# A two-layer hybrid decoder step: retention's sample states dealt out anew, and cross attention's sample values multiplied in fp32 without halves

### What is the reference?

```python
# retention (layer 0), H = 4 heads, Dk = 256, Dv = 512; for a sample the state s0 is an input
att = jnp.einsum('bthd,bshd->btsh', qc, kc) * decay
y = jnp.einsum('btsh,bshe->bthe', att, vc) + jnp.einsum('bthd,bhde->bthe', qc, s) * inner[:, :, None]
s = s * carry_decay[:, None, None] + jnp.einsum('bshd,sh,bshe->bhde', kc, tail, vc)
...
r = jax.nn.silu(rg) * group_rms(r.reshape(bsz, l, RET_V), RET_HEADS)
return jnp.concatenate([y, r], axis=-1) @ w_out, conv_buf, ssm_h, ret_s

# cross attention (both layers), 4 heads of 256 over 256 memory tokens; for a sample k and v are caches
q = (h @ w_q).reshape(bsz, l, X_HEADS, X_HEAD_DIM)
s = jnp.einsum('blhd,bmhd->bhlm', q, k) * (X_HEAD_DIM ** -0.5)
p = jax.nn.softmax(s, axis=-1)
o = jnp.einsum('bhlm,bmhd->blhd', p, v).reshape(bsz, l, D_MODEL)
return o @ w_o
```

### Which lines change?

The 32 retention states are dealt to other slots: the old rule used every slot from 3 to 28, six of them with two items (3, 7, 11, 16, 20, 24). The new one puts one item into each of the slots 3 to 15, and one or two into each of 16 to 29, two in 17, 20, 23, 26 and 29. In cross attention the halves `vh`, `vl`, `pmh`, `pml` and the stage `SplitV` go; TensorE multiplies `pm` and `vc` in fp32. Two value buffers (four samples) stand in place of one, the second in the place of half the key buffers, filled once 12 key blocks are used; the values of samples 0 to 2 are multiplied behind chunk 2, of 3 to 5 behind chunk 3, of 6 and 7 behind the `Linear`.

```diff
             ret_at[2] = [RetStart()]
-            slot = lambda i: 3 + i * 26 // N_RET
+            slots = list(range(3, 16)) + [c for c in range(16, 30) for _ in range(1 + (c % 3 == 2))]
+            slot = lambda i: slots[i]
             for i in range(N_RET):
                 ret_at[slot(i)].append(RetItem(i))
...
-                vh=place("vh", [P, 2, 2, D], F32R, at=R + 65792), vl=place("vl", [P, 2, 2, D], F32R, at=R),
-                pm=place("pm", [P, 8, 64], at=R + 92160), pml=place("pml", [P, 8, 64], F32R, at=R + 92160),
-                pmh=place("pmh", [P, 8, 64], F32R, at=R + 94208),  sc=place("sc", [P, 2, 32], at=R + 86272),
+                pm=place("pm", [P, 8, 64], at=R + 92160), sc=place("sc", [P, 2, 32], at=R + 86272),
...
-                 vc=place("vc", [P, 2, 2, D], at=R))
+                vc=[place(f"vc{i}", [P, 2, 2, D], at=R + at) for i, at in enumerate((0, 65792))])
...
-            def load_v(e, u):
-                e.dma_start(B.vc[:, u // 2 % 2, u % 2, :], A["cache_mem_v"][layer, u // 2, (u % 2) * P:(u % 2 + 1) * P].rearrange("p h d -> p (h d)")).then_inc(vc_in[u % 4], 16)
+            def load_v(e, b):
+                for m_ in range(2):
+                    e.dma_start(B.vc[b // 2 % 2][:, b % 2, m_, :],
+                                A["cache_mem_v"][layer, b, m_ * P:(m_ + 1) * P].rearrange("p h d -> p (h d)")).then_inc(vc_in[b % 4], 16)
...
                     mem_split(e)
-                    for u in range(4):
-                        load_v(e, u)
+                    for b in range(2):
+                        load_v(e, b)
...
                     e.tensor_copy(B.pm[:, :, 0:64:9].rearrange("p (m h) b -> p m h b", m=2),
                                   B.pTs[:, :].rearrange("p (m b h) -> p m h b", m=2, b=NS)).then_inc(X["pm"], 1)
-                    e.wait_ge(X["pmh"], lc + 1)
-                    e.tensor_tensor(B.pml[:, :, :], B.pm[:, :, :], B.pmh[:, :, :].bitcast(F32), ALU.subtract).then_inc(X["pml"], 1)
-
-                def act(S, e):
-                    e.wait_ge(X["pm"], 2 * lc + 2)
-                    nc.scalar.activation(B.pmh[:, :, :], B.pm[:, :, :], ACT.Copy).then_inc(X["pmh"], 1)
-
-            class SplitV(Stage):
+
+            class LaterV(Stage):
+                def pool(S, e):
+                    e.wait_ge(X["kused"], 2 * NS * lc + 12)
+                    for b in (2, 3):
+                        load_v(e, b)
+
+            class SampleValues(Stage):
                 def __init__(S, b):
                     S.b = b
-                def act(S, e):
+                def pool(S, e):
                     b = S.b
-                    if b < 2:
-                        e.wait_ge(X["kused"], 2 * NS * (lc + 1))
-                    for m_ in range(2):
-                        e.wait_ge(vc_in[2 * (b % 2) + m_], 16 * (4 * lc + b // 2 + 1))
-                        if b >= 2:
-                            e.wait_ge(X["spv"], 2 * (NS * lc + b - 2) + m_ + 1)
-                        nc.scalar.activation(B.vh[:, b % 2, m_, :], B.vc[:, b % 2, m_, :], ACT.Copy).then_inc(X["vh"], 1)
-
-                def dve(S, e):
-                    b = S.b
-                    for m_ in range(2):
-                        e.wait_ge(X["vh"], 2 * (NS * lc + b) + m_ + 1)
-                        e.tensor_tensor(B.vl[:, b % 2, m_, :], B.vc[:, b % 2, m_, :], B.vh[:, b % 2, m_, :].bitcast(F32),
-                                        ALU.subtract).then_inc(X["vl"], 1)
-
-            class SampleValues(Stage):
-                def __init__(S, b):
-                    S.b = b
-                def pool(S, e):
-                    for u in (2 * S.b, 2 * S.b + 1):
-                        if u + 4 < 2 * NS:
-                            e.wait_ge(X["spv"], 2 * NS * lc + u + 1)
-                            load_v(e, u + 4)
+                    if b + 4 < NS:
+                        e.wait_ge(X["spv"], NS * lc + b + 1)
+                        load_v(e, b + 4)
                 def pe(S, e):
                     b = S.b
                     if b == 0:
-                        e.wait_ge(X["pml"], lc + 1)
+                        e.wait_ge(X["pm"], 2 * lc + 2)
+                    e.wait_ge(vc_in[b % 4], 32 * (2 * lc + b // 4 + 1))
                     for m_ in range(2):
-                        e.wait_ge(X["vl"], 2 * (NS * lc + b) + m_ + 1)
                         for h in range(XH):
                             o = psum[0:NS, 4 + h // 2, (h % 2) * XD:(h % 2 + 1) * XD]
-                            ph, pl = B.pmh[:, m_ * XH + h, b * 8:b * 8 + 8], B.pml[:, m_ * XH + h, b * 8:b * 8 + 8]
-                            vh, vl = B.vh[:, b % 2, m_, h * XD:(h + 1) * XD], B.vl[:, b % 2, m_, h * XD:(h + 1) * XD]
-
-                            e.matmul(o, ph, vh, start=b == 0 and m_ == 0 and h % 2 == 0, stop=False)
-                            e.matmul(o, ph, vl, start=False, stop=False)
-                            m = e.matmul(o, pl, vh, start=False, stop=b == NS - 1 and m_ == 1 and h % 2 == 1)
-                        m.then_inc(X["spv"], 1)
+                            m = e.matmul(o, B.pm[:, m_ * XH + h, b * 8:b * 8 + 8], B.vc[b // 2 % 2][:, b % 2, m_, h * XD:(h + 1) * XD],
+                                         start=b == 0 and m_ == 0 and h % 2 == 0, stop=b == NS - 1 and m_ == 1 and h % 2 == 1)
+                    m.then_inc(X["spv"], 1)
...
-            SV, SP = [SampleValues(b) for b in range(NS)], [SplitV(b) for b in range(NS)]
+            SV = [SampleValues(b) for b in range(NS)]
             Linear(W, 4, KD, 2, by_cols(W, D), (B.mh, B.ml), dve=v_out, cols=256, turned=True, early=True,
-                   hooks={0: [SampleSoftmax()] + k_turn, 1: SP[0:2] + prob_turn + [MaskProbs()] + SV[0:2],
-                          2: SP[2:4] + SV[2:4], 3: SP[4:6] + SV[4:6]})
+                   hooks={0: [LaterV(), SampleSoftmax()] + k_turn, 1: prob_turn + [MaskProbs()], 2: SV[0:3], 3: SV[3:6]})
...
-            for b in (6, 7):
-                stages.extend([SP[b], SV[b]])
+            stages.extend(SV[6:8])
```

More of the change, by code:

```diff
@@ L1804, in build @@
         X = {n: sem_of("x_" + n) for n in ("mem_in", "score", "nmax", "exp", "prob", "pv", "oh", "ol", "qb", "kused", "smax", "sexp", "sprob",
-                                           "spv", "soh", "sol", "qh", "ql", "vh", "vl", "pm", "pmh", "pml", "ost", "spo")}
+                                           "spv", "soh", "sol", "qh", "ql", "pm", "ost", "spo")}
         KR = 8
@@ L2006, in pool @@
                 def pool(S, e):
-                    for u in (2 * S.b, 2 * S.b + 1):
-                        if u + 4 < 2 * NS:
-                            e.wait_ge(X["spv"], 2 * NS * lc + u + 1)
-                            load_v(e, u + 4)
+                    b = S.b
+                    if b + 4 < NS:
+                        e.wait_ge(X["spv"], NS * lc + b + 1)
+                        load_v(e, b + 4)
                 def pe(S, e):
@@ L2014, in pe @@
                     if b == 0:
-                        e.wait_ge(X["pml"], lc + 1)
+                        e.wait_ge(X["pm"], 2 * lc + 2)
+                    e.wait_ge(vc_in[b % 4], 32 * (2 * lc + b // 4 + 1))
                     for m_ in range(2):
-                        e.wait_ge(X["vl"], 2 * (NS * lc + b) + m_ + 1)
                         for h in range(XH):
                             o = psum[0:NS, 4 + h // 2, (h % 2) * XD:(h % 2 + 1) * XD]
-                            ph, pl = B.pmh[:, m_ * XH + h, b * 8:b * 8 + 8], B.pml[:, m_ * XH + h, b * 8:b * 8 + 8]
-                            vh, vl = B.vh[:, b % 2, m_, h * XD:(h + 1) * XD], B.vl[:, b % 2, m_, h * XD:(h + 1) * XD]
-                            e.matmul(o, ph, vh, start=b == 0 and m_ == 0 and h % 2 == 0, stop=False)
-                            e.matmul(o, ph, vl, start=False, stop=False)
-                            m = e.matmul(o, pl, vh, start=False, stop=b == NS - 1 and m_ == 1 and h % 2 == 1)
-                        m.then_inc(X["spv"], 1)
+                            m = e.matmul(o, B.pm[:, m_ * XH + h, b * 8:b * 8 + 8], B.vc[b // 2 % 2][:, b % 2, m_, h * XD:(h + 1) * XD],
+                                         start=b == 0 and m_ == 0 and h % 2 == 0, stop=b == NS - 1 and m_ == 1 and h % 2 == 1)
+                    m.then_inc(X["spv"], 1)
             class SampleRows(Stage):
                 def dve(S, e):
-                    e.wait_ge(X["spv"], 2 * NS * (lc + 1))
+                    e.wait_ge(X["spv"], NS * (lc + 1))
                     e.tensor_copy(B.ost[:, :, :], psum[0:NS, 4:6, :]).then_inc(X["ost"], 1)
```

### Where does the old version spend its time?

One profiled execution on the slowest core, in us unless ns is written; L12 is line 12 of the kernel. 1 busy time (PEld: TensorE's weight loads), 2 busy tenths in 40 slices (PEclk: granted clock), 3 DMA queues, 4 the chain that ended last, 5 costly groups with the idle time before them and its releaser, 6 DMA issues. The chain is left out here.

```text
span 2137.1 us, 34753 instructions
## 1 busy us (share of the span) xinstructions
PE 1899.1 (89%) x13685; PEld 1723.2 (81%) x13685; DVE 1339.4 (63%) x2344; ACT 869.0 (41%) x1134; POOL 204.6 (10%) x291
## 2 busy tenths in 40 slices
PE   6999895998987689988899999999878698899996
PEld 5999895897764346977699999999857697679996
DVE  4665595687875665468566656665543577557654
ACT  4333354245655443342344334334313542434332
POOL 0001100100110011110110010002010020110011
PEclk9999898899999899998999999999975798899998
DMA  6656852334975478575546567656514276626652
GB/s 181 177 162 185 158 173 76 119 99 132 279 240 163 137 227 281 172 261 178 197 124 185 164 176 197 177 166 197 173 21 151 90 245 209 222 62 179 186 157 88
DMA packets 462781, 361.49 MB, mean 169 GB/s; under 512 B 12297, under 2 KB 435493, under 8 KB 462629
## 3 DMA queue, kind: packets, MB, share of 16 engines
q1 hardware_dynamic: 409056, 254.35, 40.4%
q0 software_dynamic: 20192, 71.95, 11.1%
q10 hardware_dynamic: 33424, 33.70, 4.7%
HBM read 321.49 MB, written 38.66 MB: 169 GB/s over the span
## 5 line engine op out<-in xcount | busy, mean ns | idle before, releaser
L214 DVE TENSOR_TENSOR wlo<-raw,whi 128x2048 fp32r<-128x2048 f32 (+2 forms) x262 | 558.6, 2132 | 279.6 <-ACT whi L208 278.9
L255 PE MATMUL psum<-xnh,whi 128*128 128x264 f32 x2328 | 679.4, 292 | 8.0 <-DVE cols L929 7.6
L256 PE MATMUL psum<-xnl,whi 128*128 128x264 f32 x2328 | 669.4, 288 | 0.0
L257 PE MATMUL psum<-xnh,wlo 128*128 128x264 f32 x2328 | 668.3, 287 | 0.0
L208 ACT ACTIVATE whi<-raw 128x2048 fp32r<-128x2048 f32 (+2 forms) x262 | 463.5, 1770 | 167.3 <-DMA raw<-in_w_ffn_out 75.3
L255 PEld LDWEIGHTS psum<-xnh,whi 128*128 128x128 f32 x2328 | 449.6, 193 | 28.7 <-issue 19.4
L256 PEld LDWEIGHTS psum<-xnl,whi 128*128 128x128 f32 x2328 | 449.4, 193 | 0.5
L257 PEld LDWEIGHTS psum<-xnh,wlo 128*128 128x128 f32 x2328 | 446.4, 192 | 0.0
L255 PE MATMUL psum<-Hh,whi 128*128 128x264 f32 x704 | 200.5, 285 | 0.0
L257 PE MATMUL psum<-Hh,wlo 128*128 128x264 f32 x704 | 200.0, 284 | 0.0
L256 PE MATMUL psum<-Hl,whi 128*128 128x264 f32 x704 | 199.1, 283 | 0.0
(11 more groups left out here) (502 smaller groups left out, 3258.6 us busy)
## 6 DMA issues: line engine op xcount, KB each, us to landing
raw<-in_w_ffn_in SPq DMA_DIRECT2D x176, 512.0 KB, 4.8
raw<-in_w_in_ab SPq DMA_DIRECT2D x88, 512.0 KB, 4.5
raw<-in_w_ffn_out SPq DMA_DIRECT2D x64, 384.0 KB, 3.9
raw<-in_w_ffn_out SPq DMA_DIRECT2D x64, 320.0 KB, 3.2
sb<-in_state_ret POOLq DMA_DIRECT2D x32, 512.0 KB, 4.9
out<-sb ACTq DMA_DIRECT2D x32, 512.0 KB, 3.5
raw<-in_w_out_ab SPq DMA_DIRECT2D x32, 512.0 KB, 5.0
kc<-in_cache_mem_k POOLq DMA_DIRECT2D x32, 512.0 KB, 6.4
```

Of the source, the lines that this page charges most:

```text
L214: nc.vector.tensor_tensor(wlo[:, c % SLOTS, 0:m], raw[:, c % SLOTS, 0:m], whi[:, c % SLOTS, 0:m].bitcast(F32), ALU.subtract).then_inc(lo_d ...
L255: e.matmul(out, a, hi[:, kk, 0:S.cols], start=first, stop=False)
L256: e.matmul(out, a, lo[:, kk, 0:S.cols], start=False, stop=False)
L257: m = e.matmul(out, b, hi[:, kk, 0:S.cols], start=False, stop=final)
```

### What were the times without the change?

| what | value |
|---|---|
| median of 3 runs | 2137.05 us (2133.16 to 2140.55) |
| the profiled execution's own time | 2139.05 us |
| its span | 2137.1 us |
| mean granted TensorE clock | 0.928 |
| TensorE matmul busy | 1899.1 us, 89% |
| VectorE busy | 1339.4 us, 63% |
| ScalarE busy | 869.0 us, 41% |
| GpSimd busy | 204.6 us, 10% |
| HBM traffic over the span | 169 GB/s |

### What did the forecast say?

TensorE (89% busy) was taken to bound the kernel; 11 us from cross attention, 2 us from retention and 4 us for the clock behind removed waits sum to 17 us saved: 2120 us, between 2108 and 2133.

### What happened to the run time?

The edit hardly moved the run time (-0.28%).

| | before | after |
|---|---|---|
| median, 20 runs of each, side by side | 2133.47 us | 2129.40 us |
| ratio of after to before, 95% interval | | 0.9972 (0.9963 to 0.9981), about 6 us less |
| the profiled execution's own time | 2139.05 us | 2129.77 us |
| its span | 2137.1 us | 2128.0 us |
| mean granted TensorE clock | 0.928 | 0.927 |

The kernel became about 6 us faster (4 to 8 us by the interval); 17 us were forecast, and 2129.4 us lies inside the forecast range. The two medians alone differ by 4.1 us; the ratio compares runs made side by side and is used here. The profiled execution of before is slower than 19 of the 20 timed ones, so its 9 us to the one of after are not all the change's: identical code ahead of the retention states took 630.05 us up to the first of them before and 631.54 us after.

What follows compares the result with a forecast made beforehand.

Steps and rivals of the forecast that it cites:

- the last pair also ends one slot ahead of the rows' turn, 2 us: Retention, ahead of the turn that transposes the sample rows: the last two states ending one slot before it cost 2 us.
- The clock behind cross attention's removed waits: Cross attention: with the waits before the sample values removed, TensorE gets a higher clock, 4 us saved.
- The gain under g: Retention: dealing states singly takes 4 us of wait and 2 us of clock off each of two places, 12 us saved.
- The pairs' price under y: Retention: new pairs under y wait 1.28 us each, the one behind the last four applied rows about 5 us.
- Cross attention's waits and product: Cross attention's sample values: 17 of 18.6 us of waits go, fp32 products add 12 us, 6 us return; net 11 saved.
- The fp32 product's extra price: Cross attention's sample values: each of 128 fp32 products takes about 0.10 us more than three half products, 12 us.

### Why the forecast of 17 us became 6 us

The measured outcome is the sum of two effects that were measured alone: cross attention without halves makes the kernel 0.50% (10.7 us) faster, and the new deal of retention's states makes it 0.22% (4.7 us) slower. Forecast were 15 us and 2 us of gain. So cross attention's direction was right and its size too high, and the new deal went the other way: of the 11 us that are missing, 6.7 are the new deal's and 4.3 cross attention's. The main cause of the deal's loss, and the largest single error of the forecast, is one place: two of the 32 states now stand directly ahead of the turn, in which TensorE transposes the rows that all states have produced; TensorE waits there for 4.92 us.

**The step that failed** is the one that priced this place: "the last pair also ends one slot ahead of the rows' turn, 2 us". It costs 6.9 us by the trace and about 9 by the times. With nothing but the last two states put there (cross attention changed, all other states in their old slots) the kernel took 9.2 us more (0.43% by the ratios; about 5 to 14 us by their intervals). With the last state half a chunk earlier, and six pairs spread in front of it, the whole change took 9.4 us less; some 2.6 us of that are two other waits that went too. I had priced the update of one state. In the trace the way goes through two queues: the last state's store waits in ScalarE's queue for the update, the split of the next weight chunk stands behind it (1.91 us on ScalarE, 2.29 on VectorE), and the copy that the turn needs stands behind that. No run took the store or the split out of this order. TensorE idles 4.92 us; then its granted clock is 0.50, 1.2 GHz, where it was 1.00 in the same place before, and the next steps, up to the output projection's second half, take 8.96 us in place of 6.98. The Trainium skill, "TensorE: Matmul & The Clock Gate", section "What's actually happening", has the lower clock as the default state that only activity releases; by that rule a wait can cost more than its length, and the trace agrees, with 0.50 in the 4 us in which the work resumed.

**The clock behind cross attention's removed waits** was the other term that failed: 4 us of gain were forecast for it. The old sample values took 44.5 us in layer 0 and 47.6 us in layer 1 in the execution with only the new deal, the new ones, in the execution with only cross attention changed, 39.9 us in both: 12.3 us gained within the stretch, where 11 were forecast. But from its end to the output projection layer 0 took 26.3 us in place of 24.6, and layer 1 23.8 in both: 1.7 us lost, where 4 were to be gained. Together that is 10.6 us, close to the 10.7 of the times. The profile of before, which was read for the forecast, shows more clock to gain: with a stretch at 0.50 in layer 1 (1860 to 1870 us) it took 77.0 us from the turn of the probabilities to the output projection, where the other old execution took 71.4 in the same code. My share of clock came from that one execution. Measured against it, too, layer 0 loses 2.6 us behind the stretch, and layer 1 gains 2.4.

**The gain under g was too high**: 12 us forecast (8 of waits, 4 of clock), about 7 measured. From the first state to the first of the y stretch 138.5 us became 124.5 us, of which the three states that left take 6.7 us (2.24 each). The waits for updates fell by 6.5 us, so hardly 1 us is clock: from 670 to 730 us, around the two pairs that were taken apart, the granted clock was 0.82 to 0.84 before and 0.83 after. Taking a pair apart was thought to take 4 us off each of two waits of 7.43 us; they became 4.33 and 5.39 us. VectorE's applied rows must be made before the next update, and the next single state waits for them too.

**The pairs' price under y was too high**: about 8 us forecast for waits. One wait is 2.76 us behind the last applied rows where 5 were feared, and there are no more places of 1.28 us than before (two); all waits for updates from the second state of this stretch on grew from 4.1 to 5.3 us. The errors under g and under y nearly cancel, which is luck; the one at the turn stayed. So it is luck too, in part, that the kernel with the last state half a chunk earlier took 2119.93 us, the 2120 us of the forecast.

**Cross attention's waits and product were right.** Both waits, 18.6 us in all, are gone where 17 were counted. The fp32 product's extra price was put at 12 us; with three fp32r products of the same shape in its place the stretch is 6.0 us shorter in layer 0 and 6.2 in layer 1, and the kernel 9.7 us faster by the medians, 12.4 by the ratios. So the price is wholly on the path, and the transfers of the values don't hide it. The Trainium skill, "FP8 and Floating Point Precision", section "TensorE Precision Notes", has true fp32 as four passes of the array, the fourth being low by low, which the three products leave out; the trace agrees in kind, with 0.094 us less for each product of 256 columns.

### What carries over to other kernels?

When pieces of a side chain are dealt out anew between matmuls, look first at what consumes the last piece. Count every instruction that stands in program order between the piece and its consumer on all engines, not the piece's own; here half a chunk of TensorE work in between was enough to hide them. A wait of 4.9 us on the bounding engine showed as 6.9 us in the trace, because the clock fell in it, and as about 9 in the times. Replacing three half products by one fp32 product pays only if the waits and splits that go are worth more than the fourth pass; here 18.6 us of waits against about 12. A share for the clock should not be read from one execution: the same code took 71.4 and 77.0 us in two.

### What did the runs show of the hardware that was not expected?

The clock behind a stretch without a gap was lower than behind the same stretch with gaps, in layer 0 only. Granted clock in 10 us stretches; first before, then after:

```profile
1060.00:1070.00 10.00, 7.29 (x43) 5.47 (x44) 5.86 (x21) 3.88 (x12) 0.00 (x0) 1.00 0.00 1
1070.00:1080.00 10.00, 8.82 (x46) 6.52 (x45) 4.43 (x9) 4.57 (x9) 0.00 (x0) 1.00 0.01 2
```

```profile
1050.00:1060.00 10.00, 8.97 (x38) 5.23 (x36) 5.48 (x19) 2.46 (x9) 0.00 (x0) 1.00 0.00 2
1060.00:1070.00 10.00, 7.30 (x37) 5.55 (x37) 5.09 (x18) 3.36 (x11) 0.00 (x0) 0.81 0.01 2
1070.00:1080.00 10.00, 8.88 (x34) 6.50 (x34) 3.40 (x8) 4.19 (x9) 0.00 (x0) 0.85 0.00 0
```

The busy time of TensorE is the same in the stretches from 1060 us on (7.29 and 7.30, 8.82 and 8.88 us), yet the clock is 1.00 in the one and 0.81 and 0.85 in the other. In all five executions profiled with the new values, where TensorE was busy without a gap for 34 to 40 us ahead, the prompt's values of layer 0 took 9.9 to 10.2 us; in both with the old values 8.2 us. In layer 1 all five took the short time (8.2 us), though the same stretch without a gap stood ahead, and of the two old ones 8.15 and 9.81 us. So the missing gaps alone don't explain it; why layer 0 falls each time was not tried and stays open.

Single executions also differ by several microseconds in code that is identical: the first spread row came between 625.9 and 632.9 us in the seven profiles.
